# Sample q times state and the context tokens' output projection on 32-column groups of TensorE's array

### What does this kernel compute?

```python
q = rotary(q.reshape(B, L, N_HEADS, DK), pos)
k = rotary(k.reshape(B, L, N_HEADS, DK), pos) * (DK ** -0.5)
o, R = retention(q, k, v, ret_state)     # o = masked (q k^T) v + xi * (q @ state);  R = gamma^L * state + k^T v
...
m = sigmoid(g_a) * a + sigmoid(g_r) * r
x1 = x + rmsnorm(einsum('bld,de->ble', m, w_out), g_post_mix)
h2 = rmsnorm(x1, g_pre_ffn)
up = einsum('bld,df->blf', h2, w_up)     # then a causal convolution over 3 tokens, gated MLP, w_down
```

### Which lines change?

q times state of the sample tile: four sequences form one step. Their q operands are 32 columns wide each (8 used) instead of 128, and each sequence's matmul is put on its own 32-column group of the array, writing its own 32 rows of PSUM; the sequences are taken in the order 0, 4, 8, 12, 1, ... so that the four of a step lie in the four groups. The count of these matmuls stays at 128. The bf16 states get 8 slots in place of 4, the loaded f32 states 5 in place of 4. k^T v stays one sequence at a time.

The output projection of the 2 context tokens: for each of the 16 pieces of WO, the four 512-column quarters go to the four column groups and land in one PSUM bank, at rows 0, 32, 64 and 96. ScalarE copies that bank to SBUF, and four small DMAs gather the rows into `yc`, from which the tile's chain goes on. Tile 1 now takes the pieces of WO in the order of their arrival, and the transposes of tiles 0 and 1 both stand behind the matmuls of tile 2.

```diff
     def sample(k):
         for _ in range(k):
+            if cast[0] in (5, 9, 13) or cast[0] == 16 and ("qR", 3) not in steps:
+                steps.append(("qR", (cast[0] - 1) // 4 - (cast[0] < 16)))
             if cast[0] < 16:
                 steps.append(("cast", cast[0]))
...
+def seq_no(k):
+    return 4 * (k % 4) + k // 4
...  (TensorE)
+                    elif step == "qR":
+                        w.wait_ge(v_st, ("qTm", hp))
+                        w.wait_ge(a_cast, (hp, 4 * n + 3))
+                        for h in range(2):
+                            for g in range(4):
+                                s = seq_no(4 * n + g)
+                                ins = e.matmul(PH(14 + h)[32 * g:32 * g + 32, :], lhsT=qTm[:, h, s * 32:(s + 1) * 32],
+                                               rhs=Rb[(4 * n + g) % 8][:, h, :], start=False, stop=(n == 3),
+                                               skip_group_check=True, tile_position=(0, 32 * g))
                     elif step == "seq":
                         s = n
-                        w.wait_ge(v_st, ("qTm", hp))
-                        w.wait_ge(a_cast, (hp, s))
-                        for h in range(2):
-                            ins = e.matmul(PH(14 + h), lhsT=qTm[:, h, s * 128:(s + 1) * 128], rhs=Rb[s % 4][:, h, :],
-                                           start=False, stop=(s == 15), skip_group_check=True)
-                        ins.then_inc(p_att.h, p_att.up(("qR", hp, s)))
                         w.wait_ge(v_st, ("km", hp, s))
...
             def transpose_h2(t):
-                pb = 4 * (t % 2)
+                pb = 6 if t == CTX else 4 * (t % 2)
...
+                if t == 0:
+                    claim(0, 1)
+                    for kc in range(16):
+                        w.wait_ge(d_wo[kc], "all")
+                        w.wait_ge(v_m, ("m", kc // 4, kc % 4))
+                        for nb in range(4):
+                            ins = e.matmul(ps[32 * nb:32 * nb + 2, 0:512], lhsT=mT[:, kc, 0:2],
+                                           rhs=WO[:, kc, nb * 512:(nb + 1) * 512], start=(kc == 0), stop=(kc == 15),
+                                           tile_position=(0, 32 * nb), skip_group_check=True)
+                    ins.then_inc(p_out.h, p_out.up(t))
+                    release((0, 1), (a_b, "yc"))
+                    continue
-                order = ([(kc, nb) for kc in range(16) for nb in (2, 3, 0, 1)] if t == 0 else
+                order = ([(kc, nb) for kc in range(16) for nb in (2, 3, 0, 1)] if t == 1 else
                          [(kc, nb) for nb in (2, 3, 0, 1) for kc in range(16)])
...
-                if t > 0:
+                if t == 2:
+                    transpose_h2(0)
+                if t > 1:
                     transpose_h2(t - 1)
...  (ScalarE)
-                        w.wait_ge(d_st[n % 4], (hp, n))
-                        if n >= 4:
-                            w.wait_ge(p_att, ("qR", hp, n - 4))
-                        e.copy(out=Rb[n % 4], in_=Rs[n % 4]).then_inc(a_cast.h, a_cast.up((hp, n)))
+                        w.wait_ge(d_st[n % 5], (hp, n))
+                        if n >= 8:
+                            w.wait_ge(p_att, ("qR", hp, n // 4 - 2))
+                        e.copy(out=Rb[n % 8], in_=Rs[n % 5]).then_inc(a_cast.h, a_cast.up((hp, n)))
...
+                if t == 0:
+                    e.copy(out=yg[0:98, 0:512], in_=ps[0:98, 0:512]).then_inc(a_b.h, a_b.up("yc"))
+                    w.wait_ge(d_yc, "all")
...  (VectorE: the squares on ScalarE and this read yc for t == 0)
-                if t > 0:
+                if t == 2:
+                    evict_h2(0)
+                if t > 1:
                     evict_h2(t - 1)
...  (SyncE)
             load_bx(0)
             e.dma_start(out=GB, in_=gvec[0].partition_broadcast(128)).then_inc(d_gb.h, d_gb.up("mix", 16))
             load_bx(1)
+            w.wait_ge(a_b, "yc")
+            for nb in range(4):
+                e.dma_start(out=yc[0:2, nb * 512:(nb + 1) * 512], in_=yg[32 * nb:32 * nb + 2, 0:512]).then_inc(
+                    d_yc.h, d_yc.up("all", 16))
```

More of the change, by code:

```diff
@@ L232, in build_program @@
               ("STm0", 512), ("STm1", 512), ("kpp0", 512), ("kpp1", 512), ("kS", 512), ("on0", 1024), ("on1", 1024),
[1 row of a table removed]
[1 row of a table added]
               ("kppm", 1024), ("spare", 544))
         place(A["st"], B_W, ("sret", 4 * NF), ("sr", 4 * NF), ("sa", 4 * NF))
-        place(B_MISC, B_W, ("bx0", 8192), ("bx1", 8192), ("yg", 8192), ("bb0", 4096), ("bb1", 4096), ("GB", 8192))
+        place(B_MISC, B_W, ("bx0", 8192), ("bx1", 8192), ("yg", 8192), ("bb0", 4096), ("bb1", 4096), ("GB", 8192), ("yc", 8192))
         place(B_W - 16384, B_W, ("UT", 16384))
@@ L275, in build_program @@
             "a_gl", "a_dn"))
-        d_tab, d_ident, d_cs0, d_cs, d_band, d_wpool, d_u, d_nr, d_np, d_sc0, d_sc, d_nc, d_misc, d_gb = map(S, (
+        d_tab, d_ident, d_cs0, d_cs, d_band, d_wpool, d_u, d_nr, d_np, d_sc0, d_sc, d_nc, d_misc, d_gb, d_yc = map(S, (
             "d_tab", "d_ident", "d_cs0", "d_cs", "d_band", "d_wpool", "d_u", "d_nr", "d_np", "d_sc0", "d_sc", "d_nc", "d_misc",
-            "d_gb"))
+            "d_gb", "d_yc"))
         d_x = [S("d_x%d" % i) for i in range(3)]
@@ L285, in build_program @@
         d_mask = [S("d_mask%d" % i) for i in range(2)]
-        d_st = [S("d_st%d" % i) for i in range(4)]
-        d_sto = [S("d_sto%d" % i) for i in range(4)]
+        d_st = [S("d_st%d" % i) for i in range(5)]
+        d_sto = [S("d_sto%d" % i) for i in range(5)]
         d_wo = [S("d_wo%d" % i) for i in range(16)]
@@ L300, in build_program @@
                   a_z, a_cast, a_sg, a_b, a_cv, a_gl, a_dn, d_tab, d_ident, d_cs0, d_cs, d_band, d_wpool, d_u, d_nr,
-                  d_np, d_sc0, d_sc, d_nc, d_misc, d_gb] + d_x + d_ht + d_wk[0] + d_wk[1] + d_qk + d_v + d_g + d_mask + d_st + d_sto
+                  d_np, d_sc0, d_sc, d_nc, d_misc, d_gb, d_yc] + d_x + d_ht + d_wk[0] + d_wk[1] + d_qk + d_v + d_g + d_mask + d_st + d_sto
                  + d_wo + d_bx + d_x1 + d_ut + d_up + d_dn + d_fg + d_fx + d_dx + d_y)
@@ L355, in build_program @@
         wpool = V("wpool", 2048, BF16, "p (k n) -> p k n", k=2)
-        qTm = V("qTm", 8192, BF16, "p (h n) -> p h n", h=2)
-        Rs = [V("st", 2048, F32, "p (h v) -> p h v", boff=2048 * i, h=2) for i in range(4)]
-        Rb = [V("Rb", 1024, BF16, "p (h v) -> p h v", boff=1024 * i, h=2) for i in range(4)]
+        qTm = V("qTm", 2048, BF16, "p (h n) -> p h n", h=2)
+        Rs = [V("st", 2048, F32, "p (h v) -> p h v", boff=2048 * i, h=2) for i in range(5)]
+        Rb = [V("Rb", 1024, BF16, "p (h v) -> p h v", boff=1024 * i, h=2) for i in range(8)]
         kppm = [V("kppm", 512, BF16, "p (h n) -> p h n", boff=512 * i, h=2) for i in range(2)]
@@ L364, in build_program @@
         GB = V("GB", 8192)
+        yc = V("yc", 8192)
         UT = [V("UT", 8192, BF16, "p (k n) -> p k n", boff=8192 * i, k=16) for i in range(2)]
@@ L576, in tensor_program @@
                         ins.then_inc(p_att.h, p_att.up(("sv", hp)))
+                    elif step == "qR":
[7 more added lines that the diff above has]
+                                               skip_group_check=True, tile_position=(0, 32 * g))
+                        ins.then_inc(p_att.h, p_att.up(("qR", hp, n)))
                     elif step == "seq":
                         s = n
-                        w.wait_ge(v_st, ("qTm", hp))
-                        w.wait_ge(a_cast, (hp, s))
-                        for h in range(2):
-                            ins = e.matmul(PH(14 + h), lhsT=qTm[:, h, s * 128:(s + 1) * 128], rhs=Rb[s % 4][:, h, :],
-                                           start=False, stop=(s == 15), skip_group_check=True)
-                        ins.then_inc(p_att.h, p_att.up(("qR", hp, s)))
                         w.wait_ge(v_st, ("km", hp, s))
@@ L796, in scalar_program @@
                         if fc == 0 and wh == 0 and c == 0:
-                            for b in range(4):
-                                w.wait_ge(d_sto[b], (hp, 12 + b))
+                            for s in range(11, 16):
+                                w.wait_ge(d_sto[s % 5], (hp, s))
                             w.wait_ge(v_st, ("Rs", hp, 15))
@@ L819, in scalar_program @@
                     w.wait_ge(p_h2, t - 2)
+                if t == 0:
+                    e.copy(out=yg[0:98, 0:512], in_=ps[0:98, 0:512]).then_inc(a_b.h, a_b.up("yc"))
+                    w.wait_ge(d_yc, "all")
                 w.wait_own(a_b)
-                e.activation(out=bb[t % 2][0:nr, :], in_=ps[0:nr, base * 512:base * 512 + 2048], func=AF.Square,
+                e.activation(out=bb[t % 2][0:nr, :],
+                             in_=yc[0:2, :] if t == 0 else ps[0:nr, base * 512:base * 512 + 2048], func=AF.Square,
                              scale=RD, accum_out=sa).then_inc(a_b.h, a_b.up(("ss", t)))
```

(25 more changed lines are left out.)

### What does the profiler show before the change?

One profiled execution on the slowest core, in us unless ns is written; L12 is line 12 of the kernel. 1 busy time (PEld: TensorE's weight loads), 2 busy tenths in 40 slices (PEclk: granted clock), 3 DMA queues, 4 the chain that ended last, 5 costly groups with the idle time before them and its releaser, 6 DMA issues.

```text
span 2215.0 us, 34022 instructions; the slowest of 8 cores (2205.6 to 2215.0 us)
## 1 busy us (share of the span) xinstructions
PE 2137.0 (96%) x12816; PEld 1205.8 (54%) x12816; DVE 930.4 (42%) x1702; ACT 820.0 (37%) x1632; POOL 106.1 (5%) x204
## 2 busy tenths in 40 slices
PE   4999999999999999999999999999999999999995
PEld 2456565556565656564445555555555555444442
DVE  4755533543364336432545455555455452000023
ACT  3354521542255125413445555555555552100010
POOL 1000010001000000100000000000000001101000
PEclk9999999999999999999999999999999999999998
DMA  9846282437434644566345343333334346917459
GB/s 181 188 128 144 73 149 50 125 82 129 80 114 86 102 84 124 90 108 142 140 137 113 58 77 60 74 65 70 70 64 75 60 76 129 168 45 133 86 181 303
DMA packets 82652, 241.78 MB, mean 109 GB/s; under 512 B 7598, under 2 KB 45610, under 8 KB 68650
## 3 DMA queue, kind: packets, MB, share of 16 engines
q0 software_dynamic: 28800, 133.95, 35.5%
q1 hardware_dynamic: 51100, 96.22, 13.5%
q10 hardware_dynamic: 2592, 9.44, 1.2%
HBM read 327.63 MB, written 46.35 MB: 169 GB/s over the span
## 4 chain that ended last, share of the span: by engine, by line
PE 89%; DMA 5%; DVE 3%; ACT 1%; issue 1%; DVEq 0%; POOL 0%; ACTq 0%; SPq 0%; POOLq 0%
PE ps L668 31%; PE ps L603 17%; PE ps L684 13%; PE ps L646 6%; PE ps L475 6%; PE ps L466 5%; PE ps L484 3%; DMA arena<-x1d 1%; PE ps L449 1%; DMA arena<-wk 1%; DMA y_main<-arena 1%; PE ps L427 1%; DMA arena<-xall 1%; PE ps L617 1%; PE ps L494 1%
## 5 line engine op out<-in xcount | busy, mean ns | idle before, releaser
L668 PE MATMUL ps<-arena 128*128 128x384 bf16 (+1 forms) x4224 | 689.4, 325 | 2.5 <-DVE arena L1118 2.5
L668 PEld LDWEIGHTS ps<-arena 128*128 128x128 bf16 x4224 | 409.4, 97 | 282.0 <-issue 4.5
L603 PE MATMUL ps<-arena 128*128 128x384 bf16 (+1 forms) x2304 | 380.3, 326 | 0.0
L684 PE MATMUL ps<-arena 128*128 128x512 bf16 x1584 | 342.2, 379 | 0.4 <-DVE arena L1206 0.4
L603 PEld LDWEIGHTS ps<-arena 128*128 128x128 bf16 x2304 | 224.5, 98 | 147.1
L684 PEld LDWEIGHTS ps<-arena 128*128 128x128 bf16 x1584 | 154.9, 98 | 187.4 <-issue 0.8
L1160 DVE SCALAR_TENSOR_TENSOR arena<-arena 128x1184 f32<-128x1184 f32 x88 | 127.7, 1452 | 263.4 <-ACT arena L878 260.3
L805 ACT ACTIVATE arena<-ps 128x386 f32<-128x386 f32 x144 | 70.0, 492 | 270.0 <-PE ps L603 231.2
L475 PE MATMUL ps<-arena 128*128 128x512 bf16 x640 | 149.2, 379 | 0.0
L466 PE MATMUL ps<-arena 128*128 128x512 bf16 x640 | 144.7, 379 | 0.0
L646 PE MATMUL ps<-arena 128*128 128x512 bf16 (+1 forms) x640 | 139.7, 379 | 0.8 <-DVE arena L1104 0.8
(11 more groups left out here) (145 smaller groups left out, 2015.6 us busy)
## 6 DMA issues: line engine op xcount, KB each, us to landing
arena<-wup POOLq DMA_DIRECT2D x44, 1024.0 KB, 7.9
arena<-wg POOLq DMA_DIRECT2D x48, 512.0 KB, 10.8
arena<-wdn POOLq DMA_DIRECT2D x44, 512.0 KB, 8.7
arena<-xall SPq DMA_DIRECT2D x17, 1024.0 KB, 8.8
arena<-sr SPq DMA_DIRECT2D x64, 256.0 KB, 3.4
nr_s<-arena SPq DMA_DIRECT2D x64, 256.0 KB, 2.2
x1d<-arena SPq DMA_DIRECT2D x9, 1024.0 KB, 4.3
arena<-x1d SPq DMA_DIRECT2D x9, 1024.0 KB, 12.2
```

Source lines behind the costliest of these rows:

```text
L603: ins = e.matmul(ps[:, bank * 512:bank * 512 + c1 - c0], lhsT=G[i % 6][:, kc, :], rhs=hT[:, kc, 126 + c0:126 + c1], start=(kc == 0), stop= ...
L668: ins = e.matmul(ps[:, bank * 512:bank * 512 + c1 - c0], lhsT=wb[:, kc, hf * 128:(hf + 1) * 128], rhs=h2T[:, kc, c0:c1], start=(kc == 0), ...
L684: ins = e.matmul(PSf(bank), lhsT=actT[:, kc, 128 * t:128 * t + 128], rhs=DS[down_slot(pc)][:, kc % 4, :], start=(kc == 0), stop=(kc == NJ ...
```

### What were the times without the change?

| | us |
|---|---|
| three timed runs: median (lowest to highest) | 2402.27 (2214.66 to 2588.3) |
| the profiled execution: its time | 2216.86 |
| its span on the slowest core, core 3 | 2215.0 |
| PE (TensorE matmul) busy in it | 2137.0 (96%) |
| DVE (VectorE) busy | 930.4 (42%) |
| ACT (ScalarE) busy | 820.0 (37%) |

### What did the forecast say?

TensorE's matmul stream, busy 2137 of 2215 us, was taken to set the end. Saving 8 us in q times state and about nothing for context tokens gave 2207 us span, 2208 as time; 2197 to 2220 in 8 of 10 cases.

### Faster or slower?

The kernel needs nearly the same time, 0.26% more.

| | before | after |
|---|---|---|
| median of 11 timed runs, us | 2214.35 | 2220.77 |
| lowest | 2211.72 | 2218.28 |
| span of core 3 in the profiled execution | 2215.0 | 2217.6 |
| mean span of the 8 cores | 2209.4 | 2214.5 |
| granted clock, mean of the cores | 0.996 | 0.992 |

The ratio of after to before is 1.0026, interval 1.0016 to 1.0036: the change makes the kernel slower, by about 6 us. Executions in which one die ran at a lower clock (2310 to 2588 us, with either kernel, the first median of before among them) are left out of the ratio.

What follows compares the result with a forecast made beforehand.

Steps and rivals of the forecast that it cites:

- The groups run at the same time: q times state: if the array's four groups run together, 32 rounds remain of 128 matmuls, 3.7 us in place of 14.6.
- The rival named in the prediction: Column groups issue one after another, drains add 5 us, late rows cost 4 more: 2225 us; slower given 0.03.
- 8 us saved in the head pairs: q times state in groups, with up to 5 us of pipeline drains, saves 6 to 11 us; 8 taken.
- no new wait would come: Whole kernel: only TensorE time that really goes, with no new wait on TensorE, counts as saved.
- the waits for the casts have slack: q times state: waits for the state casts have slack, and more slots lengthen it; no size given.
- The last piece of WO holds tile 0: Output projection: WO's last piece, issued at 1010.2, lands 8.6 us later; tile 0 ends near 1019, not 1025: 6 us.
- The second half is worth about nothing: Context tokens' output projection: tile 0 gets shorter, but its rows come late, so the gain is about nothing.
- the landing of the gather: Output projection: four DMAs stand behind 2 MB of loads, the first alone needing 13.3 us; yc comes near 1030.
- How the second half was counted: Output projection: tile 1's rows come near 1054; TensorE finishes tile 2 near 1047 and waits; before, it reached that transpose at 1053.6.

### Why was the prediction wrong?

It forecast a gain of 8 us; the kernel became about 6 us slower (2214.35 to 2220.77). The main cause is in the output projection, which became 8.2 us longer. The context tokens' rows, gathered by four small DMAs at a moment when all 16 DMA engines are full of loads, arrive 17.4 us after their issue (core 3). Each tile's rows then pass a chain of steps on ScalarE and VectorE before TensorE may transpose them, so TensorE waits 12.3 us ahead of the transposes of tiles 0 and 1. With the gather issued from ScalarE's queue and two early weight loads put off, and nothing else changed, the gather took 4.6 us there, the output projection shrank from 158.0 to 144.7 us, and the kernel took 2207.6 us against 2215.0 of the kernel before.

- *The groups run at the same time* (128 matmuls in 32 rounds of four): right. 60 matmuls of 512 columns took 3.41 us, 0.057 each, where the kernel before needs 0.22. The rival named in the prediction, groups that issue one after another, is refuted. The Trainium skill, "TensorEngine Tiling (Array Packing)", section "Theoretical Speedup", gives up to 4 times for a small dimension of at most 32; 0.22 / 0.057 = 3.8 agrees. Its section "Key Properties" says that a change of the tiling mode drains TensorE: the 16 grouped steps take about 6.5 us, some 2.8 more than their rounds, which fits, though no run shows a drain by itself.
- *8 us saved in the head pairs*: of TensorE's own work about 9.3 us went, within the forecast 6 to 11, but only 3.5 us of time (856.3 to 852.8). The step that failed is that no new wait would come. The forecast looked for one only at ScalarE's bf16 copies of the states ("the waits for the casts have slack"), and the grouped matmuls indeed wait for nothing (idle time 0.0). The wait that grew is another. The q/k transposes of a tile need a PSUM bank that ScalarE frees at the end of a chain from the retention's matmuls over VectorE, and this chain takes as long as before (5.0 us in one tile, in either kernel). Their wait rose from 5.6 to 11.4 us. With all products of q and state left out it rose to 12.6, and of 15.7 us of TensorE work only 8.7 came free. A matmul removed between the head and the end of such a chain turns into a wait.
- *The last piece of WO holds tile 0*: right; on core 3 it was issued at 1006.05 and released TensorE at 1013.5, 7.4 us later, where 8.6 was taken. Tile 0 ended 11.5 us earlier than before, counted with what the head pairs gave.
- *The second half is worth about nothing*: wrong by 8.2 us. The mechanism was the forecast one, rows that come late. The term that failed is the landing of the gather: it was put at 11 us after tile 0's end and took 18.4. Of the 2 MB of SyncE's loads ahead of it the forecast counted the first, which lands after 13.3 us, while the next landed after 21.6; and 2 MB of weight loads, issued on GpSimd's queue at the same time, were not in the sum at all. As means of the 8 cores the gathered rows come 25.5 us after the issue of WO's last piece, the second weight load 25.7. The trace of the kernel before had the numbers for both: 22.6 us to the landing of the second of SyncE's loads (the x rows) and 19.2, in the median, for the two weight loads. Late rows make 6.7 of the 8.0 us that core 3 loses in this stage. The other 1.3 had no term: the transposes and the tile behind the wait ran at the lower granted clock. With 18 idle matmuls put into that wait (one run) the transposes took 1.05 in place of 1.86 us and the output projection 1.9 us less, which shows that this part is the clock's.
- *How the second half was counted*: right. The forecast compared when tile 1's rows come (1054) with when TensorE came to them before (1053.6). TensorE's own work had become about 10 us shorter, and still rows that come no earlier than before leave nothing of that; each microsecond later is loss. With the measured landing in place of the forecast one the same sum gives the loss.

That the queue alone makes the gather late was a theory of ours that fell: issued from ScalarE's queue it still took 14.5 us on core 3, and with the two weight loads put off as well 4.6. The Trainium skill, "DMA: Bandwidth & Descriptors", section "Issuing engines are not separate DMA queues", says that DMAs of all issuing engines run on the same 16 DMA engines, and the trace agrees: a DMA share of 0.95 to 1.11 in the 2 us windows of that time, and 14.5 us for 16 KB. The queue was still worth something: as means of the 8 cores the gather took 18.0 us on SyncE's queue and 13.5 on ScalarE's.

What stays open: whether putting off the two weight loads is enough with the gather left on SyncE's queue; how much the 5 f32 and 8 bf16 slots for the states were worth by themselves, or added to the wait in the head pairs; and how the 6.5 us of the grouped steps divide into streaming and drains. None of these was tried.

### What carries over to other kernels?

A step that leaves TensorE idle for several microseconds (3.7 and 6.9 us here) costs the wait and can cost some microseconds at half clock behind it, so a piece of TensorE work that covers another engine's chain or a load is not worth its length when removed: first ask what ends behind it. Where a faster step needs a small DMA in a dependent chain, look at the DMA share in that window, over the loads of all queues; if the engines are full, see which loads nobody needs yet and put those off. Another queue alone recovered the smaller part here.

### What did the runs show of the hardware?

- Four matmuls on four 32-column groups, each with its own moving operand, run at the same time: 0.057 us per 512-column matmul, 3.41 us for 60, all four writing one PSUM bank at different rows.
- Four 4 KB copies within SBUF, issued while 2 MB of loads on SyncE's queue and 2 MB on GpSimd's were in flight, took 18.0 us on SyncE's queue and 13.5 on ScalarE's (means of the 8 cores; 17.4 and 14.5 on core 3). On ScalarE's queue with the loads of SyncE alone they took 5.4 (4.6).
- The granted clock did not fall behind a wait of 1.6 us and did fall to half behind one of 3.7 us (tiles 1 and 2 took 27.80 and 29.49 us).
